# The pool branch moved into the attention heads of a hybrid encoder layer on eight cores

### What is the reference?

```python
xn = rmsnorm(h, norm_mix_g)
proj = xn @ w_in                                  # u, q, k, v
# branch A: means over trailing windows 2/4/8/16, minus the token
y_a = multiscale_pool(u, w_pool_group, pool_scale) @ w_a_proj
# branch B: 8 heads, two softmax maps each
y_b = diff_attention(q, k, v, rel_bias, lam, lambda_init, subln_g) @ w_b_proj
g_a, g_b = split(sigmoid(xn @ w_gate + b_gate))
h = h + (g_a * y_a + g_b * y_b) @ w_out
h = h + cross_attention(rmsnorm(h, norm_cross_g), rmsnorm(mem, norm_mem_g), w_cq, w_ckv, w_co)
h = h + square(relu(rmsnorm(h, norm_mlp_g) @ w_ff1)) @ w_ff2
out = rmsnorm(h, final_norm_g)
```

### What does the change do?

- The means are computed inside heads 1 (windows 2 and 4) and 3 (windows 8 and 16), in chunks of two of the eight row tiles, and stay in SBUF; the copy through DRAM is gone. The product with the channel columns (`u`) follows in the same two heads, the group matrices in head 5, and the scaling in head 6.
- `w_a_proj` is multiplied in the last head, in the place of ck 0 and ck 1; ck 0 to 3 stand later, between the stages from b to cv.
- The memory rows are loaded in head 6, and normed and transposed in the last head.
- A raw slot is picked for a unit by the step at which the slot comes free, and not by its last unit's number. There are four more slots in the heads, and extra slots are open to units of any stage.
- The scaling of the heads moves from eight ScalarE instructions to two on VectorE.

```diff
--- before.py
+++ after.py
...
+
+U_AT = {1: 0, 3: 1}
+MIX_AT = 5
...
+        if h in U_AT:
+            wide(("u", U_AT[h]), "w_in", 0, U_AT[h] * HALF)
+        if h == MIX_AT:
+            for i in range(2):
+                _units(("mix", i), "w_pool_group", i * HALF, 0, 4, 1)
     gate_units(HEADS - 1)
+    for i in range(2):
+        wide(("a", i), "w_a_proj", 0, i * HALF)
 
...
+    for i in range(2):
+        wide(("b", i), "w_b_proj", 0, i * HALF)
+    _pair("out", "w_out")
     ck_units(1)
-    for g in range(GROUPS):
-        _units(("u", g), "w_in", 0, g * CDH, 4, 2)
-    wide(("b", 0), "w_b_proj", 0, 0)
-    for i in range(2):
-        _units(("mix", i), "w_pool_group", i * HALF, 0, 4, 1)
-    wide(("b", 1), "w_b_proj", 0, HALF)
-    _pair("a", "w_a_proj")
+    _pair("cq", "w_cq")
     ck_units(2)
-    _pair("out", "w_out")
     ck_units(3)
...
-    for i in range(4):
-        _transposes("mem", i, bank=(6, 7, 2, 6)[i], high=False)
...
         if last:
-            ck_steps(0, banks=(0, 1))
+            _place(("a", 0), 0)
+            linear("a", 0)
         else:
             k_part(h + 1, 0, 1)
             k_part(h + 1, 1, 0)
         for i in range(2):
             _transposes("probs", h, i, high=False)
         if last:
-            ck_steps(1, hi=1, banks=(2, 3))
+            for i in range(4):
+                _transposes("mem", i, bank=(4, 5, 6, 7)[i])
         else:
             k_part(h + 1, 1, 1)
-        _place(("attend", h), 1 if last else 3)
...
         if last:
-            ck_steps(1, lo=1)
...
-            if h % 2:
+            if h in U_AT:
+                u = U_AT[h]
                 for j in range(4):
                     v_job((h + 1) // 2, j)
-    _turn[0] = 0
-
-    def u_steps(i):
-        _place(("u", i))
-        for g in (2 * i, 2 * i + 1):
-            for j in range(2):
-                _step("u", g, j, units=[FIRST[("u", g)] + j])
+                    if j == 0:
+                        for gl in range(2):
+                            _place(("u", u, "group", gl), 3 - gl)
+                    linear("u", u, lo=j, hi=j + 1)
+            elif h == MIX_AT:
+                v_job((h + 1) // 2, 0)
+                for i in range(2):
+                    _transposes("u cols", i)
+                for j in range(1, 4):
+                    v_job((h + 1) // 2, j)
+                    if j < 3:
+                        _place(("mix", j - 1), 3)
+                        _step("mix", j - 1, units=[FIRST[("mix", j - 1)]])
+                for i in range(2):
+                    _transposes("mixed", i)
+
...
-    u_steps(0)
+    ck_steps(0, hi=1)
     for i in range(2):
         _transposes("heads", i)
-    u_steps(1)
-    _transposes("u cols", 0)
+    ck_steps(0, lo=1)
     _place(("b", 0))
-    linear("b", 0, hi=2)
-    _transposes("u cols", 1)
-    linear("b", 0, lo=2)
-    for i in range(2):
-        _place(("mix", i))
-        _step("mix", i, units=[FIRST[("mix", i)]])
+    linear("b", 0)
     _place(("b", 1))
-    linear("b", 1, hi=1)
-    for i in range(2):
-        _transposes("mixed", i)
-    linear("b", 1, lo=1)
-    two("a")
-    ck_steps(2, hi=1)
+    linear("b", 1, hi=3)
     _transposes("merged", 0)
-    ck_steps(2, lo=1)
-    _transposes("merged", 1)
-    two("out")
-    ck_steps(3, hi=1)
-    for i in range(2):
-        _transposes("h cross", i)
-    ck_steps(3, lo=1)
+    linear("b", 1, lo=3)
+    two("out", {3: lambda: _transposes("merged", 1)})
+    _transposes("h cross", 0)
+    ck_steps(1, hi=1)
+    _transposes("h cross", 1)
+    ck_steps(1, lo=1)
     two("cq")
     _transposes("cq cols", 0)
+    ck_steps(2, hi=1)
+    _transposes("cq cols", 1)
+    ck_steps(2, lo=1)
...
+def _slots(pools, free):
 
 
     used = {}
     result = []
     for u in range(len(UNITS)):
-        slots = [(used.get(slot, -1), slot, step) for count0, count, first, last, step in pools
+        slots = [(used.get((n, slot), -1), n, slot, step) for n, (count0, count, first, last, step) in enumerate(pools)
                  if first <= u < last for slot in range(count0, count0 + count)]
-        before, slot, step = min(slots, key=lambda s: s[:2])
+        before, n, slot, step = min(slots, key=lambda s: (free(s[0]) if s[0] >= 0 else DONE[s[3]] if s[3] else -1, s[2]))
         result.append((slot, before, DONE[step] if step else 0))
...
-HIGH_ACT = FIRST["ck", 1]
+HIGH_ACT = FIRST["a", 1]
 HIGH_AHEAD = 2
 RAW_POOLS = [
     (0, 4, 0, END, None),
-    (4, 1, FIRST["v", 1], END, ("scores", 1, 0)),
-    (5, 2, FIRST["ck", 1] + 1, END, ("gate", HEADS - 1, 1)),
-    (7, 1, FIRST["b", 1], END, ("heads", 1)),
-    (8, 2, FIRST["ck", 3], END, ("merged", 1)),
-    (10, 4, FIRST["b", 0], FIRST["cv", 0] + 4, ("attend", HEADS - 1)),
-    (14, 4, FIRST["up", 0] + 2, END, ("cv", 1, 3)),
+    (4, 1, 0, END, ("u", 1, 3)),
+    (5, 2, 0, END, ("gate", HEADS - 1, 1)),
+    (7, 1, 0, END, ("heads", 1)),
+    (8, 2, 0, END, ("merged", 1)),
+    (10, 2, 0, FIRST["cv", 0] + 4, ("attend", HEADS - 1)),
+    (12, 2, 0, FIRST["cv", 0] + 4, ("a", 1, 3)),
+    (18, 4, 0, FIRST["ck", 0], ("k", HEADS - 1, 1, 1)),
+    (14, 4, FIRST["up", 0], END, ("cv", 1, 3)),
 ]
 SPLIT_POOLS = [
     (0, 4, 0, END, None),
-    (4, 4, FIRST["b", 0] + 2, FIRST["up", 0] + 8, ("u", GROUPS - 1, 1)),
+    (4, 4, 0, FIRST["up", 0] + 8, ("k", HEADS - 1, 1, 1)),
     (8, 2, FIRST["up", 0], END, ("cross scores", 1)),
     (10, 2, FIRST["up", 0], END, ("cross out", 1)),
 ]
-RAW_SLOTS = sum(p[1] for p in RAW_POOLS)
+RAW_SLOTS = 22
+
+
+def _split_at(u):
...
-            def store_pooled(n):
-
-                half, g = divmod(n, GROUPS)
-                sp.wait_ge(pooled, n + 1)
-                c = slice((2 * g + half) * HALF, (2 * g + half + 1) * HALF)
-                sp.dma_start(pooled_scratch[:, c], PB[:, n % 2, :]).then_inc(pooled_stored[n % 2], 16)
-
             load_bias(0)
-            load_units(4, 7)
-
-            sp.wait_ge(x_lo, KT + KT // 2)
-            sp.wait_ge(x_summed, KT - 1 + KT // 2 - 1)
-            for i in range(2):
-                sp.dma_start(MN[:, i, :], t["mem"][0, i * P:(i + 1) * P, :]).then_inc(mem_loaded, 16)
-            for n in range(4):
-                store_pooled(n)
-            load_units(7, 11)
-            for n in range(4, 6):
-                store_pooled(n)
-            load_units(11, split_before_bias(0))
-            store_pooled(6)
+            load_units(4, split_before_bias(0))
             load_bias(1)
-            store_pooled(7)
             sp.wait_ge(bias_stored, 16)
             sp.dma_start(GATE[:], t["b_gate"][0].partition_broadcast(P)).then_inc(gate_bias_loaded, 16)
             for h in range(1, HEADS):
                 if h > 1:
                     load_bias(h)
-                loaded = split_before_bias(h - 1)
                 if h == HEADS - 1:
-                    load_units(loaded, loaded + 4)
-                    loaded += 4
                     sp.wait_ge(tensor_done, DONE["k", h, 0, 1])
                     for i in range(2):
-
-                        sp.wait_ge(pooled_stored[i], 16 * GROUPS)
-                    sp.dma_start(PL[:].rearrange("p g k c -> p (g k c)"), pooled_scratch).then_inc(pooled_loaded, 16)
-                load_units(loaded, split_before_bias(h))
+                        sp.dma_start(MN[:, i, :], t["mem"][0, i * P:(i + 1) * P, :]).then_inc(mem_loaded, 16)
+                load_units(split_before_bias(h - 1), split_before_bias(h))
 
...
-            def windows(lo, hi):
-
-
-                for n in range(lo, hi):
-                    half, g = divmod(n, GROUPS)
-                    x = XR[:, 4 * half:4 * half + 4, :]
+            def windows(i, j):
+
+                n = 4 * i + j
+                x = XR[:, 2 * j:2 * j + 2, :]
+                done = 2 * j if i == 0 else 8 + 4 * j
+                for g in range(2 * i + 2):
                     src, dst = (x, WA, WB, WA)[g], (WA, WB, WA, WB)[g]
                     w = 1 << g
                     width = XW - 2 * w + 1
-                    if n >= 2:
-
-                        pool.wait_ge(pooled, n - 1)
-                    if n:
-                        pool.wait_ge(window, n)
+                    if g < 2 and n:
+
+                        pool.wait_ge(pooled, 2 * n - 1 + g)
+                    if done + g:
+                        pool.wait_ge(window, done + g)
                     nc.gpsimd.tensor_tensor(dst[:, :, 0:width], src[:, :, 0:width], src[:, :, w:w + width],
...
+            def u_part(i, j):
+                accs = [fill(what) if j == 0 else PS[BANK[what][0]] for what in (("u", i, "group", gl) for gl in range(2))]
+                pe.wait_ge(pooled_lo, 4 * i + j + 1)
+                wh, wl = unit(FIRST["u", i] + j)
+                n = j % 2
+                for gl in range(2):
+                    c = slice(gl * CDH, (gl + 1) * CDH)
+                    for k in range(2):
+                        ins = product(accs[gl][:, 0:CDH], PLH[:, n, gl, k, :], PLL[:, n, gl, k, :], wh[:, k, c],
```

(274 more changed lines are left out.)

388 lines of the change are left out of this document (155 added, 233 removed).

### Where does the old version spend its time?

One profiled execution on the slowest core, in us unless ns is written; L12 is line 12 of the kernel. 1 busy time (PEld: TensorE's weight loads), 2 busy tenths in 40 slices (PEclk: granted clock), 3 DMA queues, 4 the chain that ended last, 5 costly groups with the idle time before them and its releaser, 6 DMA issues.

```text
span 555.4 us, 7264 instructions; the slowest of 8 cores (539.9 to 555.4 us)
## 1 busy us (share of the span) xinstructions
PE 504.4 (91%) x2802; PEld 430.8 (78%) x2802; DVE 373.3 (67%) x446; ACT 288.1 (52%) x437; POOL 116.4 (21%) x77
## 2 busy tenths in 40 slices
PE   1989977999999999999997869999898898998995
PEld 0678954889988998889986868788687676886884
DVE  0886998777057704572177767989774488976895
ACT  1863642333143212331243888756775569978682
POOL 0599676243023401431141000000000000000000
PEclk9979988999999999999998979999999999998998
DMA  7947184854032700471089989979994599999981
GB/s 187 299 101 208 63 239 135 208 125 142 1 84 75 222 1 15 138 182 46 1 154 323 255 240 283 296 269 274 291 323 171 153 327 322 322 275 318 294 332 44
DMA packets 65378, 107.40 MB, mean 193 GB/s; under 512 B 3336, under 2 KB 25096, under 8 KB 65088
## 3 DMA queue, kind: packets, MB, share of 16 engines
q1 hardware_dynamic: 65200, 106.86, 65.5%
q10 hardware_dynamic: 144, 0.09, 0.1%
HBM read 104.27 MB, written 2.66 MB: 193 GB/s over the span
## 4 chain that ended last, share of the span: by engine, by line
PE 54%; DVE 16%; DMA 14%; ACT 9%; issue 4%; POOL 2%; SPq 0%; DVEq 0%; ACTq 0%; POOLq 0%
PE bank L844 16%; PE bank L846 15%; PE bank L845 15%; DVE w_lo L1549 6%; ACT w_hi L1218 3%; DMA w_raw<-in_w_in 3%; DMA w_raw<-in_w_ckv 3%; DMA w_raw<-in_w_ff 3%; PE transpose_banks L869 3%; DMA w_raw<-in_w_co 3%; DMA x_t<-in_x_keys_t 2%; POOL w_hi L767 1%; PE score_banks L906 1%; PE score_banks L907 1%; PE bank L922 1%
## 5 line engine op out<-in xcount | busy, mean ns | idle before, releaser
L1549 DVE TENSOR_TENSOR w_lo<-w_raw,w_hi 128x1024 fp32r<-128x1024 f32 x170 | 212.4, 1287 | 38.9 <-ACT w_hi L1218 19.9
L1218 ACT ACTIVATE w_hi<-w_raw 128x1024 fp32r<-128x1024 f32 x128 | 130.2, 1054 | 37.1 <-DMA w_raw<-in_w_ff 12.6
L767 POOL TENSOR_SCALAR w_hi<-w_raw 128x1024 fp32r<-128x1024 f32 x42 | 55.2, 1323 | 102.5 <-PE bank L846 63.5
L844 PE MATMUL bank<-w_hi,x_t_hi 128*128 128x256 f32 x256 | 74.6, 292 | 0.9 <-DVE w_lo L1549 0.9
L845 PE MATMUL bank<-w_lo,x_t_hi 128*128 128x256 f32 x256 | 73.6, 288 | 0.0
L846 PE MATMUL bank<-w_hi,x_t_lo 128*128 128x256 f32 x256 | 73.6, 287 | 0.0
L1673 DVE CUSTOM_DVE_ANT_0 scores<-score_banks,bias_tile 128x1024 f32<-128x1024 f32 x16 | 19.6, 1224 | 69.0 <-PE score_banks L907 69.0
L844 PE MATMUL bank<-x_t_hi,w_hi 128*128 128x512 f32 x128 | 52.5, 410 | 0.4 <-DVE w_lo L1549 0.3
L844 PEld LDWEIGHTS bank<-w_hi,x_t_hi 128*128 128x128 f32 x256 | 50.4, 197 | 1.9 <-DVE w_lo L1549 1.5
L844 PE MATMUL bank<-w_hi,act_t_hi 128*128 128x512 f32 (+1 forms) x120 | 47.6, 397 | 4.5 <-DVE act_t_lo L1851 3.0
L846 PE MATMUL bank<-x_t_hi,w_lo 128*128 128x512 f32 x128 | 51.1, 400 | 0.0
(11 more groups left out here) (216 smaller groups left out, 1038.2 us busy)
## 6 DMA issues: line engine op xcount, KB each, us to landing
w_raw<-in_w_ff SPq DMA_DIRECT2D x64, 512.0 KB, 14.0
w_raw<-in_w_in SPq DMA_DIRECT2D x32, 512.0 KB, 9.8
w_raw<-in_w_gate SPq DMA_DIRECT2D x16, 512.0 KB, 9.3
w_raw<-in_w_ckv SPq DMA_DIRECT2D x16, 512.0 KB, 14.8
x_t<-in_x_keys_t SPq DMA_DIRECT2D x8, 512.0 KB, 11.3
bias_tile<-row_scratch SPq DMA_DIRECT2D x8, 512.0 KB, 6.5
w_raw<-in_w_b_proj SPq DMA_DIRECT2D x8, 512.0 KB, 10.0
w_raw<-in_w_a_proj SPq DMA_DIRECT2D x8, 512.0 KB, 12.2
```

The source lines that it names most:

```text
L767: nc.gpsimd.tensor_scalar(WH[slot][:], WR[RAW[u][0]][:], 1.0, 1.0, ALU.mult, ALU.mult).then_inc(w_hi, 1)
L844: mm(acc, ah, bh, start=start, stop=False)
L1218: A(WH[slot][:], WR[RAW[high][0]][:], ACT.Copy).then_inc(w_hi_act, 1)
L1549: V.tensor_tensor(WL[slot][:], WR[RAW[split][0]][:], WH[slot][:].bitcast(F32), ALU.subtract).then_inc(w_lo, 1)
```

### What were the times without the change?

| | before |
|---|---|
| measured time, median of 3 runs | 562.09 us (558.0 to 579.44) |
| profiled execution, its own time | 557.23 us |
| its span, slowest core | 555.4 us (cores 539.9 to 555.4) |
| TensorE busy | 504.4 us (91%) |
| VectorE busy | 373.3 us (67%) |
| ScalarE busy | 288.1 us (52%) |
| GpSimd busy | 116.4 us (21%) |
| HBM read, written | 104.27 MB, 2.66 MB |

### Faster or slower?

Change in run time: +1.1%.

| | before | changed |
|---|---|---|
| measured time, median of 6 runs | 559.47 us (557.8 to 579.44) | 571.61 us (565.43 to 604.78) |
| ratio | 1 | 1.011, 95% interval 1.0063 to 1.0157 |
| profiled execution, its own time | 557.23 us | 565.52 us |
| span, slowest core | 555.4 us | 563.7 us |
| TensorE busy | 504.4 us | 500.5 us |

The changed kernel is 1.1% slower, about 6 us.

The account below looks back on a forecast made before the run. The prediction took TensorE's idle time in the gap behind the dense heads as what could be saved. Terms 14 + 4 + 6 - 5 gave 19 us won and a forecast of 543 us, between 528 and 556.

Parts of the forecast that it names:

- 14 us from the gap: 280 to 340 us, behind the heads: 50.5 busy us of TensorE would take about 46 at full clock, saving 14 us.
- ahead of the heads: 40 to 90 us: pooling and memory rows leave busy VectorE; TensorE could win 8 us, counted as 4.
- later loads: Stretch that waits for DMA: some 10 MB fewer there let later weights start earlier, estimated at 6 us.
- of costs: Heads: pooling shares VectorE and GpSimd with the score chain, memory norm precedes last head's exponentials on ScalarE; 5 us lost.
- the moved work isn't saved: Heads grow by the moved work: about 22 us channels, at most as much for w_a_proj, 5.5 us group matrices.
- The strongest way to the other side: In-order pooling chunks, low and high parts and output copies delay odd heads 5 us each, last head 10; about 562 us.

### Why was the prediction wrong?

The forecast was 543 us, 3% faster; the change made the kernel 1.1% slower. **The main cause: in heads 1 and 3 the pooling stands on VectorE ahead of the weight splits that the next matmuls need, and TensorE, which had been nearly full there, waits.** Heads 0 to 3 grew from 123.4 to 144.4 us, of which 11.5 are the moved channel products and 9.5 waits. With the means left out, all loads, splits and matmuls kept, these heads took 134.3 us (123.4 + 11.5 is 134.9), and the kernel went from 1.010 to 0.992 of the time of the kernel before.

The sum was 14 us from the gap behind the heads, 4 ahead of the heads and 6 from later loads, less 5 of costs: 19 us won. By the waits of the middle core they came to -4.7, 1.6, 1.6 and, in heads 0 to 6, -9.8: 11.3 us lost (the slowest core's span grew by 8.3).

- **That the moved work isn't saved, and the heads grow by it**: right; moved work sums to about zero. Its size was misread. The forecast took 0.23 us for a matmul of 256 columns, but the row it read belongs to a gate product, and that has 512. The two spacings, in TensorE's timeline of the kernel before and of the changed one:

```profile
246.56 0.40 PE L845 MATMUL bank<-w_lo,own_t_hi 128*128 128x512 f32 x1
246.79 0.39 PE L846 MATMUL bank<-w_hi,own_t_lo 128*128 128x512 f32 x1
```

```profile
139.80 0.28 PE L841 MATMUL bank<-w_lo,x_t_hi 128*128 128x256 f32 x1
139.92 0.28 PE L842 MATMUL bank<-w_hi,x_t_lo 128*128 128x256 f32 x1
```

  The starts are 0.23 us apart at 512 columns and 0.12 at 256, at a granted clock of 1.00 (2.4 GHz) in both stretches. So the channels are 11.5 us, w_a_proj 10.9 and the group matrices 2.9, not 22, up to 22 and 5.5; the sum wasn't touched by that. (The Trainium skill, "TensorE: Matmul & The Clock Gate", section "Back-to-back issue gap", gives N ÷ 2.4 GHz plus 2.5 ns for the isolated gap, by which 512 columns take 216 ns and 256 take 109; the trace agrees within 14 ns. For a sustained stream the same section has 131 ns at 512 columns; here the starts stay 230 ns apart.)
- **14 us from the gap between 280 and 340 us**: this is the step that failed. The forecast took the gap for a property of the work that leaves that stretch, and counted w_a_proj among what goes where transfers have room. What the runs show in its place: the waits there hang in good part on the order of the loads. In both kernels the DMA queue issues the bias row of the last head only when the scores of head 6 are read, and nearly all weights of the last head behind it. The queue's own waits for those readings, in all heads together, before and changed (us, times, longest):

```profile
SPq L703 <- DVE neg_max L1673: 136.1, 7, 33.2
SPq L711 <- DVE neg_max L1698: 119.7, 7, 28.8
```

  The change kept that order, added 1 MB of memory rows in between, and put the 4 MB of w_a_proj behind it too. The waits from the last head's first scores to the first cross scores were 15.9 us before and 20.6 after. Issuing four of these loads ahead of the bias row took the last head from 23.3 to 16.2 us and the kernel from 1.010 to 0.995 of the kernel before. So about 7 us of the changed kernel's 20.6 hang on an order of issue that the change doesn't touch; what the others hang on isn't shown.
- **4 us ahead of the heads**: the time to the first scores fell by 3.4 us, but 1.8 of it are memory transposes that only moved to the last head. VectorE's busy time between 40 and 90 us did fall, from 42.19 to 35.34 us, but TensorE's rose only from 44.30 to 45.32.
- **6 us from later loads**: the stages behind the first cross scores lost 1.6 us of waits. DMA had room in the heads, yet stood at 0.18 between 280 and 310 us, as its queue waited for scores.
- **5 us of costs**: right in kind, about half of what came. In heads 0 to 3 alone it is 9.5 us (the last head's 3.3 us are in the gap's -4.7). The forecast had priced the pooling's instructions as work on an engine with room (in the changed kernel VectorE is busy 49.88 of 71.90 us in heads 0 and 1), and not as a delay of what stands behind them in its queue: 1.8 us of chunk ahead of a split whose data had been there for 19 us.
- **The strongest way to the other side**, that the in-order chunks delay the odd heads and the gap only moves, is in the main what happened. It had been given 562 us, the time of the kernel before: every gain eaten up, with 10 us of the delay in the last head. The kernel ended 1.1% above that, with more of the loss in heads 1 and 3 and 3.3 us in the last head.

What stays open: the run without means leaves out VectorE's chunks and low parts and ScalarE's high parts together, and the share of each isn't shown. Without GpSimd's sums alone the kernel stayed at 1.012, but the waits shifted, so this doesn't price the sums by themselves. And another place for one chunk doesn't help: with the second chunk of each of these heads behind the splits of the values' weights, the wait ahead of those values went, others grew, and the kernel came to 1.019. Both edits together, without the means and with the four loads ahead of the bias row, gave 0.979, so even without the two causes the 3% of the forecast weren't reached.

### What carries over to other kernels?

Ask of a gap in the profile which wait ends it and in what queue that wait stands, before counting it as won; work that is moved away takes no gap along when the gap belongs to the order of issue. An engine that is 60 to 70% busy can still have no free slots where something dense hangs on the next instruction in its queue: price an insertion by the wait of what comes behind it. And read a duration together with its operand's shape.

### What was not expected of the hardware?

VectorE's small pooling instructions took twice as long or more while GpSimd was at work: with GpSimd's sums left out and its high parts beside them, 0.83 us and 0.98 in the place of 0.42 and 0.19. In the changed kernel a low part, 1.22 us in the median, took 2.72 beside GpSimd's addition of the mask to the bias tile (197.31 to 199.66 us):

```profile
198.01 2.72 DVE L1561 TENSOR_TENSOR w_lo<-w_raw,w_hi 128x1024 fp32r<-128x1024 f32 x1
```

```profile
197.31 2.35 POOL L755 TENSOR_TENSOR bias_tile<-bias_tile,mask 128x1024 f32<-128x1024 f32 x1
```

The Trainium skill, "SBUF — State Buffer", section "Who interferes with whom", says that a VectorE tensor_tensor with both inputs in SBUF contends with GpSimd's reads, and calls the ports that the two share an exclusive lock. The trace agrees: had the low part begun when the mask addition ended, at 199.66, its 1.22 us would end at 200.88, and it ended at 200.73. This low part is the one that the longest wait in heads 0 to 3 (3.23 us, ahead of the values of head 3) ended with, so some 1.5 us of that wait are the neighbour and not the queue. And taking GpSimd's sums away didn't free VectorE: GpSimd's next instructions came to stand beside it.
